# First feed-forward with its residual kept feature-major and its second product weight-stationary

### What does this kernel compute?

```python
D_MODEL, SEQ, N_META, D_FF = 1024, 256, 16, 2816

def rms_norm(x, g):
    ms = jnp.mean(x * x, axis=-1, keepdims=True)
    return x * lax.rsqrt(ms + EPS) * g

def swiglu(h, w_in, w_out):
    gate, up = jnp.split(h @ w_in, 2, axis=-1)
    return (jax.nn.silu(gate) * up) @ w_out

# first block; then the second block, not touched here
h = concatenate([pad, meta_tokens, x], axis=1)
h = h + 0.5 * swiglu(rms_norm(h, ffn1_norm), ffn1_w_in, ffn1_w_out)      # the stage that changes
h = h + token_mixer(rms_norm(h, mix_norm), ..., w_in, ...)               # its first products follow
h = h + 0.5 * swiglu(rms_norm(h, ffn2_norm), ffn2_w_in, ffn2_w_out)
```

### What does the change do?

The residual of the first feed-forward is held as `h_t`, features on partitions and all 272 tokens along the free axis. At the start the raw rows are transposed at once and multiplied with the gain, one number per partition, while they are split; the row scale is found meanwhile, spread over all partitions by a matmul with ones, and multiplied in when the gate is read and again when the second product is read. The second product has the weights stationary, as the first. Its result is added to `h_t`, and the split of the mixer's operand is taken from there; six lifts transpose the sum back into rows, from which the mixer's row scale comes. The two gains of these norms are fetched one number per partition in place of rows spread over all partitions.

```diff
-    def products_by_feature(blocks, epilogue):
+    def products_by_feature(blocks, operand, epilogue):
...
+    def operand_of_columns(k, gain_i, ready):
+
+        item = add("columns_split", source=h_t[:, k, :], gain=first_gains[:, gain_i, k:k + 1], hi=x_t.hi[:, k, :],
+                   lo=x_t.lo[:, k, :], ready=(ready, first_gain_marks[gain_i]),
+                   operand_freed=tuple(m for t in ALL_TILES for m in x_t.free.get(t, ())))
...
-    def pre_norm_whole(t, gain, units=0):
+    def row_scale(t, marks):
         n = ROWS[t]
         r = stat()[0:n, :]
-        x_t.forget(t)
-        sums = [square_sum(h[t][0:n, s], h_ready[t][i]) for i, s in enumerate(HALVES)]
-        p, _ = rsqrt_of_halves(r, sums, EPS)
-        marks = [add("rows_scaled", to=row[t][0:n, s], rows=h[t][0:n, s], scale=r, gain=gain.ap(n, i * COLS, COLS),
-                     ready=(p, gain.mark())).on("dve") for i, s in enumerate(HALVES)]
-        gain.done(marks[1])
-        defer(lambda: turn_row(t, marks), units)
+        sums = [square_sum(h[t][0:n, s], marks[i]) for i, s in enumerate(HALVES)]
+        p, x_t.mean[t] = rsqrt_of_halves(r, sums, EPS)
+        x_t.scale[t] = (r, p)
+        return sums[1][1]
+
+    def scale_on_all_partitions():
+
+        bank, freed = banks.take()
+        tmp, tmp_freed = temps.take()
+        parts = [(bank[:, FIRST_TOKEN[t]:FIRST_TOKEN[t] + ROWS[t]], tmp[0:ROWS[t], FIRST_TOKEN[t]:FIRST_TOKEN[t] + ROWS[t]],
+                  x_t.scale[t], ROWS[t]) for t in ALL_TILES]
+        item = add("spread_scale", parts=parts, freed=tmp_freed, bank_freed=freed, to=scale_t[:, :], source=bank[:, 0:KEYS])
...
     h_ready[0] = (m, m)
-    load_gain()
     m = fetch("sp", h_main[:, 1, :], w["x"][0, P:SEQ, :])
...
+    first_gain_marks = [fetch("pool", first_gains[:, i, :], w[k][0:1].rearrange("a (c p) -> p (a c)", p=P), slow=True)
+                        for i, k in enumerate(("ffn1_norm", "mix_norm"))]
...
+    turn_columns(0, 0, 4)
+    turn_columns(1, 0, 4)
+    mark = turn_columns(META, 0, KC)
     split_next()
-    pre_norm_whole(META, pre)
-    flush()
+    for k in range(0, 4):
+        operand_of_columns(k, 0, mark)
+    turn_columns(0, 4, 4)
+    mark = turn_columns(1, 4, 4)
+    for k in range(4, KC):
+        operand_of_columns(k, 0, mark)
+    split_next()
+    for t in ALL_TILES:
+        row_scale(t, h_ready[t])
...
         if kind == "gate":
-            silu_ready[f] = add("gate_silu", to=kept, source=got, ready=(mark,), freed=silu_free.get(f, ())).on("act")
-            banks.give(bank, silu_ready[f])
+            item = add("gate_silu", to=kept, source=got, scale=scale_t[:, :], ready=(mark, scale_t_ready[0]),
+                       freed=silu_free.get(f, ()))
+            silu_ready[f] = item.on("act")
+            banks.give(bank, ("gate_scaled", item.n + 1))
...
-    products_by_feature(stages["ffn1_in"], hidden_by_feature)
-    add_half("ffn1", hid, lambda t: pre_norm(t, mix_pre, META))
+    products_by_feature(stages["ffn1_in"], x_t, hidden_by_feature)
+    def rows_again(t):
+
+        n = ROWS[t]
+        for half in range(2):
+            bank, freed = banks.take()
+            item = add("lift", turns=[(bank[0:n, i * P:(i + 1) * P],
+                                       h_t[:, 4 * half + i, FIRST_TOKEN[t]:FIRST_TOKEN[t] + n]) for i in range(4)],
+                       evicts=[(h[t][0:n, HALVES[half]], bank[0:n, :], 1.0)], rows_ready=(h_t_ready[KC - 1],),
+                       bank_freed=freed, freed=row_free[t])
...
+    def residual_by_feature(b, f, bank, mark):
+        k = b.name[1] * (COLS // P) + f
+        if k == 4:
+            stage_ends()
+        tmp, freed = temps.take()
+        item = add("residual", source=bank[:, 0:KEYS], scale=scale_t[:, :], part=tmp[:, 0:KEYS], to=h_t[:, k, :],
+                   ready=(mark,), freed=freed)
...
+        if len(waiting) == 2 or k == KC - 1:
+            for k in [waiting.pop(0) for _ in range(len(waiting) - (k < KC - 1))]:
+                operand_of_columns(k, 1, h_t_ready[k])
+        if k == KC - 1:
+            for t in ALL_TILES:
+                defer(lambda t=t: rows_again(t), 7 if t < META else 8)
+                defer(lambda t=t: find_scale(t), 7 if t < META else 8)
+
+    products_by_feature(stages["ffn1_out"], hid, residual_by_feature)
...
-    products(stages["mix_in"][:3], lambda b: (x_t, 0), mixer_in, tail=0)
+    products(stages["mix_in"][:3], lambda b: (x_t, 0), mixer_in, lead=0, tail=0)
...
+        def columns_split(it):
+            on.wait_all(it.ready)
+            on.wait_ge(signal["columns_split.act"], it.n + 1)
+            dve.scalar_tensor_tensor(out=it.lo, in0=it.source, scalar=it.gain, in1=it.hi.bitcast(F32), op0=ALU.mult,
+                                     op1=ALU.subtract).then_inc(signal["columns_split.dve"], 1)
...
+        def gate_silu(it):
+            on.wait_all(it.ready)
+            on.wait_all(it.freed)
+            dve.tensor_tensor(it.to, it.source, it.scale, ALU.mult).then_inc(signal["gate_scaled"], 1)
+
+        def residual(it):
+            on.wait_all(it.ready)
+            on.wait_all(it.freed)
+            dve.scalar_tensor_tensor(out=it.part, in0=it.source, scalar=0.5, in1=it.scale, op0=ALU.mult,
+                                     op1=ALU.mult).then_inc(signal["residual_read"], 1)
+            on.wait_ge(signal["residual_read"], it.n + 1)
+            dve.tensor_tensor(it.to, it.part, it.to, ALU.add).then_inc(signal["residual.dve"], 1)
```

More of the change, by code:

```diff
@@ L198 @@
     "split": ("act", "dve"), "product": ("pe",), "turn": ("pe", "act", "dve"), "lift": ("pe", "act"),
-    "square": ("act",), "rsqrt": ("dve", "pool"), "rows": ("dve",), "rows_scaled": ("dve",), "gained": ("dve",),
+    "square": ("act",), "rsqrt": ("dve", "pool"), "rows": ("dve",), "gained": ("dve",),
     "add_normed": ("dve",), "add_half": ("dve",), "add_whole": ("dve",), "glu_gate": ("act",), "glu_up": ("dve",),
     "identity": ("pool",), "masks": ("pool", "act"), "table_ones": ("pool",), "bias_rows": ("pe", "dve"),
-    "gate_silu": ("act",), "gated_up": ("act", "dve"), "keep": ("act",), "keep_gate": ("dve",),
+    "gate_silu": ("act",), "turn_columns": ("pe", "dve"), "columns_split": ("act", "dve"), "residual": ("dve",),
+    "spread_scale": ("dve", "pe", "act"), "gated_up": ("act", "dve"), "keep": ("act",), "keep_gate": ("dve",),
     "head_scale": ("act", "pool"), "head_rows": ("dve",), "forget_weights": ("act", "dve"),
@@ L228, in two_blocks @@
     h_main = sb("h", [P, 2, D])
-    of_meta = sb("h_meta_and_row", [P, 2, HEADS // 2 * KEYS])
+    h_t = sb("h_t", [P, KC, KEYS])
+    first_gains = sb("first_gains", [P, 2, KC])
     row_main = sb("row", [P, 2, D])
@@ L255, in two_blocks @@
     sums_dram = nc.dram_tensor("minus_forget_sums", [HEADS, KEYS], F32, kind="Internal").ap()
-    h = [h_main[:, 0, :], h_main[:, 1, :], of_meta[0:N_META, 0, 0:D]]
-    row = [row_main[:, 0, :], row_main[:, 1, :], of_meta[0:N_META, 1, 0:D]]
+    row = [row_main[:, 0, :], row_main[:, 1, :]]
+    h = [h_main[:, 0, :], h_main[:, 1, :], row_main[0:N_META, 0, :]]
     used = [0]
@@ L338, in release @@
         advance()
-    gain_order = [w["ffn1_norm"][0:1], w["mix_norm"][0:1], w["ffn2_norm"][0:1],
+    gain_order = [w["ffn2_norm"][0:1],
                   w["g_mix_pre_2"][0:1], w["a_ln_g_2"][0:1], w["a_ln_b_2"][0:1], w["g_mix_post_2"][0:1],
@@ L459, in products_by_feature @@
                 ks = range(j * PIECE_K, (j + 1) * PIECE_K)
+                begun[0] = max(begun[0], b.at + j + 1)
+                advance()
                 for f, (bank, freed) in enumerate(held):
@@ L464, in products_by_feature @@
                                still=[(w_hi[:, slot, i, cols], w_lo[:, slot, i, cols]) for i in range(PIECE_K)],
-                               moving=[(x_t.hi[:, k, :], x_t.lo[:, k, :]) for k in ks],
-                               ready=[[m for t in ALL_TILES for m in x_t.ready[t, k]] for k in ks])
+                               moving=[(operand.hi[:, k, :], operand.lo[:, k, :]) for k in ks],
+                               ready=[[m for t in ALL_TILES for m in operand.ready[t, k]] for k in ks])
                     if j == b.pieces - 1:
@@ L470, in products_by_feature @@
                         tick()
+                for t in ALL_TILES:
+                    operand.free[t] = (item.on("pe"),)
                 release(item)
-                for t in ALL_TILES:
-                    x_t.free[t] = (item.on("pe"),)
     def square_sum(source, *marks):
@@ L536, in pre_norm @@
         defer(find_scale, (6 if t == 1 else 5) + late)
-    def pre_norm_whole(t, gain, units=0):
+    h_t_free = []
+    def operand_of_columns(k, gain_i, ready):
[3 more added lines that the diff above has]
+        for t in ALL_TILES:
+            x_t.ready[t, k] = (item.on("dve"),)
+    def row_scale(t, marks):
         n = ROWS[t]
         r = stat()[0:n, :]
-        x_t.forget(t)
-        sums = [square_sum(h[t][0:n, s], h_ready[t][i]) for i, s in enumerate(HALVES)]
```

(165 more changed lines are left out.)

### Where does the old version spend its time?

One profiled execution on the slowest core, in us unless ns is written; L12 is line 12 of the kernel. 1 busy time (PEld: TensorE's weight loads), 2 busy tenths in 40 slices (PEclk: granted clock), 3 DMA queues, 4 the chain that ended last, 5 costly groups with the idle time before them and its releaser, 6 DMA issues.

```text
span 1353.6 us, 16487 instructions
## 1 busy us (share of the span) xinstructions
PE 1295.3 (96%) x6399; PEld 1037.5 (77%) x6399; DVE 785.7 (58%) x1191; ACT 650.1 (48%) x1015; POOL 61.4 (5%) x100
## 2 busy tenths in 40 slices
PE   6999999999999999999999999999799999999997
PEld 5999967657678788888787888887576677888875
DVE  5465442457766665545566765446766657655456
ACT  5454331445455455434565555444475436554434
POOL 2000000112100000000100000002000000000000
PEclk9999999999999999999999999999899889999999
DMA  8465443435234467646554755555462316646542
GB/s 274 134 225 171 140 156 93 144 111 172 78 110 140 142 209 213 185 153 217 173 189 161 232 172 171 187 188 161 153 221 91 119 47 203 185 133 218 193 135 85
DMA packets 112831, 219.42 MB, mean 162 GB/s; under 512 B 7283, under 2 KB 12419, under 8 KB 112625
## 3 DMA queue, kind: packets, MB, share of 16 engines
q1 hardware_dynamic: 111536, 215.67, 49.5%
q0 software_dynamic: 1216, 2.70, 1.2%
HBM read 217.26 MB, written 1.08 MB: 161 GB/s over the span
## 4 chain that ended last, share of the span: by engine, by line
PE 83%; DVE 8%; ACT 4%; issue 3%; POOL 0%; DMA 0%; DVEq 0%; SPq 0%; POOLq 0%; ACTq 0%
PE bank L1526 26%; PE bank L1528 26%; PE bank L1527 26%; PE bank L1537 4%; DVE weights_lo L1795 2%; ACT weights_hi L1637 1%; ACT squares L1656 1%; ACT prob L1768 1%; DVE stats L2083 1%; PE bank L1612 1%; ACT prob L1707 1%; DMA h<-in_x 0%; DVE h L1827 0%; DVE diff L2095 0%; DVE row L1813 0%
## 5 line engine op out<-in xcount | busy, mean ns | idle before, releaser
L1795 DVE TENSOR_TENSOR weights_lo<-weights_raw,weights_hi 128x1024 fp32r<-128x1024 f32 (+1 forms) x396 | 470.9, 1197 | 376.4 <-ACT weights_hi L1637 375.4
L1637 ACT ACTIVATE weights_hi<-weights_raw 128x1024 fp32r<-128x1024 f32 (+1 forms) x396 | 406.9, 1036 | 388.9 <-PE bank L1528 342.1
L1526 PE MATMUL bank<-weights_hi,x_t_hi 128*128 128x512 f32 (+3 forms) x968 | 391.1, 404 | 25.5 <-DVE weights_lo L1795 20.9
L1527 PE MATMUL bank<-weights_lo,x_t_hi 128*128 128x512 f32 (+3 forms) x968 | 379.9, 392 | 0.0
L1528 PE MATMUL bank<-weights_hi,x_t_lo 128*128 128x512 f32 (+3 forms) x968 | 379.5, 392 | 0.0
L1526 PEld LDWEIGHTS bank<-weights_hi,x_t_hi 128*128 128x128 f32 (+1 forms) x968 | 182.7, 189 | 75.2 <-DVE weights_lo L1795 24.7
L1528 PEld LDWEIGHTS bank<-weights_hi,x_t_lo 128*128 128x128 f32 (+1 forms) x968 | 182.3, 188 | 42.5 <-issue 0.3
L1527 PEld LDWEIGHTS bank<-weights_lo,x_t_hi 128*128 128x128 f32 (+1 forms) x968 | 182.7, 189 | 36.1 <-issue 0.3
L1526 PE MATMUL bank<-x_t_hi,weights_hi 128*128 128x272 f32 x352 | 103.0, 293 | 2.0 <-DVE x_t_lo L1799 2.0
L1528 PE MATMUL bank<-x_t_hi,weights_lo 128*128 128x272 f32 x352 | 103.0, 292 | 0.0
L1527 PE MATMUL bank<-x_t_lo,weights_hi 128*128 128x272 f32 x352 | 102.4, 291 | 0.0
(11 more groups left out here) (279 smaller groups left out, 1222.7 us busy)
## 6 DMA issues: line engine op xcount, KB each, us to landing
weights_raw<-in_ffn_w_in SPq DMA_DIRECT2D x80, 512.0 KB, 4.6
weights_raw<-in_f_w_up SPq DMA_DIRECT2D x64, 512.0 KB, 3.9
weights_raw<-in_f_w_down SPq DMA_DIRECT2D x64, 512.0 KB, 3.6
weights_raw<-in_ffn_w_out SPq DMA_DIRECT2D x44, 512.0 KB, 4.5
weights_raw<-in_w_in SPq DMA_DIRECT2D x32, 512.0 KB, 3.7
weights_raw<-in_b_w_qkv SPq DMA_DIRECT2D x24, 512.0 KB, 4.3
weights_raw<-in_a_w_in SPq DMA_DIRECT2D x16, 512.0 KB, 5.2
weights_raw<-in_ple_w_gate SPq DMA_DIRECT2D x16, 512.0 KB, 3.5
```

Of the source, the lines that this page charges most:

```text
L1526: pe.matmul(it.to, sh, mh, start=it.first and i == 0, stop=False)
L1527: pe.matmul(it.to, sh, ml, start=False, stop=False)
L1637: act.activation(it.hi, it.source, ACT.Copy).then_inc(signal["split.act"], 1)
L1795: dve.tensor_tensor(it.lo, it.source, it.hi.bitcast(F32), ALU.subtract).then_inc(signal["split.dve"], 1)
```

### How long did it take before?

| what | before |
| --- | --- |
| time, median of 3 runs | 1353.66 us (1351.81 to 1354.97) |
| profiled execution, its own time | 1355.34 us |
| its span | 1353.6 us |
| TensorE busy | 1295.3 us, 96% of the span |
| VectorE busy | 785.7 us, 58% |
| ScalarE busy | 650.1 us, 48% |
| chain that ended last | TensorE 83%, VectorE 8%, ScalarE 4%, issue 3% |
| TensorE busy in the first fortieth of the span (about 34 us) | 6 tenths |
| one split of a piece | 1036 ns on ScalarE, then 1197 ns on VectorE |

### What happened to the run time?

The kernel now needs 0.79% less time.

The changed kernel takes 1342.75 us (median of 6 runs, 1340.46 to 1347.74) against 1353.57 us before on the same chip. The ratio is 0.9921, with a 95% interval of 0.9905 to 0.9937: 0.8% or 10.8 us faster, clear of noise, where 27 us were forecast. The profiled execution has a span of 1341.8 us.

What follows compares the result with a forecast made beforehand. The prediction took TensorE to bound this stage, through the spacing of its gapless matmuls. From 1353.7 us it took 25 (second product) and 4 (start) and added 2 (transition, later row scale): about 1327 us, range 1318 to 1336.

Steps and rivals of the forecast that it cites:

- 25 us saved in the second product: First feed-forward's second product: 396 matmuls at 0.232 us (92 us) become 528 at 0.126 us (67 us), removing 25 us.
- 4 us gained at the start: Kernel start: first product begins at 13 to 14.5 us instead of 18.4 us, a gain of about 4 us.
- 2 us lost at the passage to the mixer: Transition to the mixer: last four features end together, partly covered by other mixer work; with the later row scale, 2 us lost.
- The rival that the prediction named: Start: gains fetched as single numbers delay the first product some 30 us beyond the estimate, about 1357 us; chance of slower 0.02.

### Why was the prediction wrong?

The prediction added three terms: 25 us saved in the second product, 4 us gained at the start, 2 us lost at the passage to the mixer; together 1327 us, with 1318 to 1336 as its range. The kernel took 1342.75 us.

**The main cause.** The step that failed is the gain at the start. It was counted from the first matmul alone, and the later spread of the row scale was put into the 2 us of loss. In place of a gain of 4 us the changed start costs 11.4 us: the second product begins at 166.73 us, where it began at 155.31 before. TensorE stands still for 13.5 us, from 22.4 to 35.8 us, for six small matmuls that spread the row scale over the partitions. They have their place in TensorE's program after two weight pieces, and the diagonals they read come late from VectorE. With the order of VectorE and GpSimd changed so that the scale comes early, and nothing left out, the third piece started at 24.9 us in place of 37.5 and the kernel took 1325.04 us, 17.7 us less than the changed kernel. That this lies within 2 us of the forecast is in part luck: even there the second product starts at 154.22 us, only 1.1 us earlier than before, because a short wait for a split (0.6 us), the rest of the wait for the scale (1.35), the spread itself (1.0) and a stretch of slower products (1.5) take back most of the 5.4 us by which the first matmul is earlier.

**What held the scale up.** About 5 us of the wait is a transfer that has nothing to do with the scale. On VectorE the diagonals stand behind an operation on the attention sinks, which waited 5.5 us for its 4 KB. Its DMA is issued by GpSimd, behind the three row scales, and since these are now found at 19.6 to 23.2 us (6.3 to 14.2 us before, when their squares did not yet stand behind the operand's splits on ScalarE), the DMA went out at 27.3 us where it had gone out at 17.5. With that one fetch issued at 4.3 us the spread came 4.9 us earlier and the kernel took 1334.94 us; with it issued at 30.7 us the spread came 3.8 us later, and so did the second product. The rest of the wait is order again: four splits and a fifth one ahead of the diagonals on VectorE, and the ones of the spread's matmul behind the row scales on GpSimd. In the run with the early fetch the ones were done at 25.5 us and the diagonals at 30.8, so VectorE's order is what held the spread there; the two were not separated by a run, and a later place for the spread in TensorE's own program was not tried. The Trainium skill, in "TensorE: Matmul & The Clock Gate", section "Architectural detail: the array is 16× 32×32, not 1× 128×128", calls the queues of ScalarE and VectorE strictly first in, first out; the trace agrees, a split whose input ScalarE had finished at 29.2 us began on VectorE at 33.99, right behind the operation that had waited for the sinks.

**A slower stretch behind the wait, long or short.** TensorE's granted clock fell to 0.50 during the 13.5 us, and the first product's matmuls after it were spaced 0.227 us apart until 40.6 us, in place of 0.126: some 13 of them, about 1.4 us more. Cutting the wait to 1.35 us did not save this: there the clock was at 0.50 a little later, from about 25.4 to 28.7 us, and 15 matmuls stood 0.227 us apart, about 1.5 us more. So this cost is part of what the start lost, but it is no share of the 17.7 us.

**The second product was right.** The forecast was 396 matmuls at 0.232 us against 528 at 0.126 us, 25 us. Measured, 93.5 us became 66.2 us, without a gap in either. Of the 2.3 us beyond the forecast some 1.5 us are four groups of transposes of the residual, which stood between the old products (0.36 us each) and now come in the mixer; the new spacing, 66.22 us over 528, is 0.1254 us. All of it passes to the end where nothing else is in the way, as the 1325.04 us shows.

**The passage to the mixer was right in kind, and cost nothing.** The forecast put 2 us of loss there and into the later scale. The mixer's first product starts 0.13 us after the last of the second product. From there to the first attention scores the changed kernel takes 73.4 us, as before (73.3 us, both at a granted clock of 0.95), the transposes back into rows included.

**What was not in the sum at all.** The profile of the changed kernel has 4.1 us more than before between the start of the mixer's products and the end. It lies in the second block's attention, which is not touched: from its first score to its last weighing of values 88.1 us against 83.0 before, a little of which comes back elsewhere. TensorE's granted clock was 0.81 of full speed in that stretch, against 0.88 with the sinks fetched earlier and the operations of TensorE the same. The measured times point the same way without proving it: with the sinks fetched later, with them fetched earlier and with the scale early the kernel took 3.0, 2.6 and 5.2 us less than the shift of its second product alone would make it (differences of the medians less the shifts), each with some 4 us of noise, and the six runs of the changed kernel lie 7 us apart. That the later stages take longer where the granted clock is lower is in the rows; what makes it fall in one kernel and not in the other remains open. Together: 11.4 lost at the start, 27.3 saved, nothing at the passage, 4.1 lost later, 11.8 us less in the profiles (1353.6 to 1341.8) and 10.8 in the medians.

**The rival that the prediction named was of the right place and the wrong transfer.** It said that the kernel ends slower if the gains, fetched as single numbers, hold up the first product; these landed 6.6 and 7.3 us after their issue, and the first product started at 12.76 us, ahead of the forecast 13 to 14.5. The transfer that hurt was one that the change did not touch.

### What carries over to other kernels?

When a change brings an early start, don't stop the sum at the first matmul: look for the next item in each engine's program that needs something new, and follow what it needs through every engine's order, since on an engine that works in order the whole list ahead of it counts. A small transfer that nobody waited for becomes a wait when the engine that issues it gets busy later, or when a critical operation is put behind its reader. Fetches whose data are needed late can be issued first on an idle queue: issuing one 4 KB fetch 23 us earlier brought all work behind the wait forward by 4.9 us here.

### What did the runs show of the hardware that was not expected?

Small fetches that GpSimd issued took long to land beside the weight stream: the sinks' 4 KB took 6.6 us in the changed kernel, and 5.6, 7.0 and 5.2 us in the runs that issued it at 4.3, 30.7 and 5.4 us; before the change it took 3.7 us. The Trainium skill, in "DMA: Bandwidth & Descriptors", section "Anatomy of one DMA — SWDGE (gpsimd) path", gives about 2.0 us and the bytes at 436 GB/s. For 4 KB that makes an estimate of about 2 us; the traces differ from it by a factor of 1.8 to 3.5.

The granted clock fell to half behind a wait of 1.99 us in the changed kernel and stayed full behind the same wait in two kernels that differ from it by the place of one 4 KB fetch, with the same operations on TensorE; at the start of the kernel with the scale early it fell shortly behind a wait of 1.35 us. Differences of 3 us in a stage far from the edit are then no evidence on the edit.
